# Row numbers of two expert pairs by TensorE, an earlier slot load, and one tile's statistics on VectorE

**Profile.** The page is one execution under the profiler, slowest core; times in us unless marked ns, Lnnn a source line. Parts: engine busy times, 40 slices in busy tenths (PEclk is TensorE's granted clock), DMA queues, the critical chain, the costliest instruction groups (busy, mean ns, idle before and its releaser), DMA issues.

```text
span 884.6 us, 13219 instructions
## 1 busy us (share of the span) xinstructions
PE 804.5 (91%) x5121; PEld 573.2 (65%) x5121; DVE 429.4 (49%) x1074; ACT 312.7 (35%) x783; POOL 155.6 (18%) x153
## 2 busy tenths in 40 slices
PE   5999899999989897999999999989899988788885
PEld 5999889999978796678888544786233323223342
DVE  4564487777675769787246425370011111111217
ACT  6883445444363248876431201200011101001015
POOL 0001435353013371100000000013211111211000
PEclk9999999999988799999999999999999999999998
DMA  9322111121062123774722492566999999999374
GB/s 329 94 83 75 58 49 49 49 56 42 2 249 78 53 94 109 234 258 156 287 96 96 159 424 86 197 280 256 422 368 427 422 424 425 419 425 421 143 258 191
DMA packets 35999, 184.42 MB, mean 208 GB/s; under 512 B 12028, under 2 KB 12684, under 8 KB 25377
## 3 DMA queue, kind: packets, MB, share of 16 engines
q1 hardware_dynamic: 27008, 161.44, 46.9%
q0 software_dynamic: 7744, 17.86, 5.9%
q10 hardware_dynamic: 1184, 4.26, 1.2%
HBM read 171.23 MB, written 20.77 MB: 217 GB/s over the span
## 4 chain that ended last, share of the span: by engine, by line
PE 65%; DMA 16%; DVE 8%; ACT 5%; issue 2%; SPq 2%; POOL 1%; POOLq 0%; ACTq 0%; DVEq 0%
PE bank L647 10%; PE bank L648 9%; PE bank L649 9%; PE bank L1124 8%; PE bank L640 7%; DMA x_f<-in_w_gu 5%; DMA y_f<-in_w_gu 5%; PE bank L1133 4%; PE bank L741 2%; PE bank L835 2%; DMA o_sssm<-y_f 2%; PE bank L867 1%; PE bank L775 1%; SPq L527 1%; PE bank L714 1%
## 5 line engine op out<-in xcount | busy, mean ns | idle before, releaser
L647 PE MATMUL bank<-r_r,w_r 128*128 128x268 f32 x416 | 124.8, 300 | 10.9 <-DVE w_r L1645 10.3
L648 PE MATMUL bank<-y_r,w_r 128*128 128x268 f32 x416 | 119.6, 287 | 0.0
L649 PE MATMUL bank<-r_r,w_r 128*128 128x268 f32 x416 | 119.5, 287 | 0.0
L1124 PE MATMUL bank<-x_f,r_f 128*64 128x512 f32 x224 | 89.5, 626 | 10.6 <-DMA y_f<-in_w_gu 6.1
L647 PEld LDWEIGHTS bank<-r_r,w_r 128*128 128x128 f32 x416 | 79.2, 190 | 13.0 <-DVE w_r L1645 10.3
L648 PEld LDWEIGHTS bank<-y_r,w_r 128*128 128x128 f32 x416 | 79.2, 190 | 1.7 <-issue 1.7
L649 PEld LDWEIGHTS bank<-r_r,w_r 128*128 128x128 f32 x416 | 79.0, 190 | 0.0
L648 PE MATMUL bank<-w_r,r_r 128*128 128x512 f32 x192 | 75.6, 394 | 0.0
L1124 PE MATMUL bank<-y_f,r_f 128*64 128x512 f32 x160 | 73.7, 615 | 1.6 <-DVE r_f L2171 0.9
L2174 DVE TENSOR_TENSOR y_f<-bank,y_f 128x256 f32<-128x256 f32 x17 | 7.2, 424 | 132.4 <-ACT y_f L1573 124.7
L647 PE MATMUL bank<-x_r,r_r 128*128 128x512 f32 x160 | 64.2, 401 | 3.7 <-DVE w_r L1961 2.1
(11 more groups left out here) (422 smaller groups left out, 1716.8 us busy)
## 6 DMA issues: line engine op xcount, KB each, us to landing
x_f<-in_w_gu SPq DMA_DIRECT2D x14, 2048.0 KB, 28.3
y_f<-in_w_gu SPq DMA_DIRECT2D x10, 2048.0 KB, 30.8
w_f<-in_w_d SPq DMA_DIRECT2D x19, 1024.0 KB, 27.3
w_f<-in_w_f SPq DMA_DIRECT2D x26, 512.0 KB, 3.6
w_f<-in_w_t SPq DMA_DIRECT2D x5, 2048.0 KB, 8.6
w_f<-in_w_gu SPq DMA_DIRECT2D x5, 2048.0 KB, 24.7
x_f<-in_w_d SPq DMA_DIRECT2D x10, 1024.0 KB, 31.7
r_f<-in_w_gu SPq DMA_DIRECT2D x4, 2048.0 KB, 28.9
```

Source lines behind the costliest of these rows:

```text
L647: pe.matmul(out, ah, bh, start=start, stop=False)
L648: pe.matmul(out, ah, bl, start=False, stop=False)
L649: return pe.matmul(out, al, bh, start=False, stop=stop)
L1124: ins = pe.matmul(out[half, :], XT[:, k, half], wgu[s][:, k, :], start=(k == 0), stop=(k == KC - 1))
```

**Starting point.**

| quantity | value |
|---|---|
| median of 3 runs | 885.94 us (883.3 to 888.77) |
| the profiled execution's own time | 886.33 us |
| its span | 884.6 us |
| mean granted TensorE clock | 0.969 |
| PE busy | 804.5 us (91%) |
| VectorE busy | 429.4 us (49%) |
| ScalarE busy | 312.7 us (35%) |
| bytes moved by DMA | 184.42 MB, mean 208 GB/s |

**Reference program.**

```python
g_sel = jnp.argmax(g_logits, axis=-1)                  # one of 4 groups
e_in  = jnp.take_along_axis(e_logits, g_sel[:, None, None], axis=1)[:, 0]
top_v, top_i = lax.top_k(e_in, TOP_K_IN_GROUP)         # 2 of its 8 experts
top_p = jax.nn.softmax(top_v, axis=-1) * g_w[:, None]
...
hid = silu(x @ w_gate[e]) * (x @ w_up[e])              # 1024 -> 256
y   = sum over the two chosen experts of  p_e * (hid @ w_down[e])
h   = LayerNorm(ALPHA * h + y) * ln2_g + ln2_b
```

**Change tried.** The pick by one-hot matrices is left for the first pair alone. For pairs 1 and 2, VectorE makes one-hot matrices in bfloat16 (`early`), and TensorE multiplies them with the row numbers within a tile and the tile's first row (`place`), which gives the token entry of each of the 128 rows; VectorE adds the two parts and doubles them, and GpSimd gathers X of both pairs after three of its ten scatters. Slot 6 is loaded after the first pick, ahead of the loop. Apart from that, the LayerNorm statistics of prompt tile 2 go from ScalarE (`stats(2)`) to VectorE (`combined(2)`), with ScalarE giving only the root.

```diff
-N_HOT = 2
+N_HOT = 1
+N_EARLY = 2
...
 def sp_experts(sp):
             load_gate_up(sp, 5)
             load_down(sp, 6)
+            sp.wait_ge(S["xtr_mm"], N_HOT)
+            sp.wait_ge(S["h1_out"], 16 * 2 * NT)
+            load_gate_up(sp, 6)
             for b in range(1, FIRST):
...
-                if b == 1:
-                    sp.wait_ge(S["xtr_mm"], N_HOT)
-                    sp.wait_ge(S["h1_out"], 16 * 2 * NT)
-                    load_gate_up(sp, 6)
                 sp.wait_ge(S["dn_mm"], b)
...
 def pe_experts(pe):
+            def early_rows():
+                pe.wait_ge(S["hot_dv"], 2 * NT)
+                for u in range(N_EARLY):
+                    ins = group(pe, pb[5][:, 2 * u:2 * u + 2],
+                                [(early[t][0:tile_rows(t), P * u:P * (u + 1)], place[0:tile_rows(t), t, :])
+                                 for t in range(NT)])
+                ins.then_inc(S["rk_mm"], 1)
...
             turn_main_x(0)
+            early_rows()
             pe.wait_ge(S["rt_dv"], 3)
...
 def act_final(act):
             act_root(act, NT + 1)
-            stats(2)
+            act_root(act, NT + 2)
             stats(3)
...
 def dve_route(v):
             v.wait_ge(S["rk_mm"], 1)
-            for u in range(N_HOT):
+            v.tensor_copy(place[:, :, 0], pk("iota_p").broadcast_to((P, NT)))
+            for t in range(NT):
+                v.memset(place[:, t, 1:2], float(row_cols(t)[0]))
+            for u in range(N_HOT + N_EARLY):
                 ins = v.tensor_scalar(iota_hot[:, P * u:P * (u + 1)], pb[5][:, 0:P], float(P * u - 1), None, ALU.add)
...
+            for t in range(NT):
+                link(v.tensor_scalar(early[t], iota_hot[:, N_HOT * P:], near[:, t:t + 1], None, ALU.is_equal))
+                v.scalar_tensor_tensor(early[t], iota_hot[:, N_HOT * P:], near[:, NT + t:NT + t + 1], early[t],
                                        ALU.is_equal, ALU.add).then_inc(S["hot_dv"], 1)
...
 def dve_experts(v):
             empty_x("xt_ev")
+            v.wait_ge(S["rk_mm"], 3)
+            dve_link[0](v.tensor_reduce(early_n, pb[5][:, 0:2 * N_EARLY].rearrange("p (u c) -> p u c", c=2), AX, ALU.add))
+            v.tensor_scalar(early_at, early_n, 2.0, None, ALU.mult).then_inc(S["hot_dv"], 1)
...
 def dve_final(v):
+            def combined(t):
+                n = NT + t
+                st, mv = lst[(n - 1) % 2], lmv[(n - 1) % 2]
+                for i, bank in enumerate(banks_of[t]):
+                    v.wait_ge(S["w_mm"], NT + 3 * (t - 2) + i + 1)
+                    ins = v.bn_stats(st[:, 6 * i:6 * i + 6], pb[bank][:, :])
+                link(ins)
+                link(v.bn_aggr(mv[:, 0:2], st))
+                v.tensor_scalar(mv[:, 2:3], mv[:, 1:2], LN_EPS, None, ALU.add).then_inc(S["lv_dv"], 1)
...
             sample_squares()
+            combined(2)
             finished(2, 1)
...
+        def pool_early(p):
+            p.wait_ge(S["none_pl"], 2)
+            p.wait_ge(S["hot_dv"], 2 * NT + 1)
+            p.wait_ge(S["h1_out"], 16 * 2 * NT)
+            for u in range(N_EARLY):
+                b = N_HOT + u
+                pool_gather(p, X[x_buffer(b)], early_at[:, u:u + 1], f"xs_in{x_buffer(b)}")
...
 def pool_route(p):
             for k in range(2):
                 for t in range(NT):
+                    if k == 0 and t == 3:
+                        pool_early(p)
...
 def pool_experts(p):
-            for b in (N_HOT, N_HOT + 1):
-                gather_pair(b, f"xs_in{x_buffer(b)}")
             for b in range(FIRST):
-                if b:
+                if b == 0:
+                    p.wait_ge(S["xtr_mm"], N_HOT + 1)
+                    gather_pair(N_HOT + N_EARLY, f"xs_in{x_buffer(N_HOT + N_EARLY)}")
+                else:
                     p.wait_ge(S["xtr_mm"], min(b + 2, FIRST))
```

More of the change, by code:

```diff
@@ L289, in build @@
         far, base = more(2 * NT), more(2 * NT)
-        near = cut(RX + 16384 + 2 * N_HOT * P, 2 * NT)
+        near = cut(RX + 17024, 2 * NT)
         thr8 = more(EPG)
@@ L307, in build @@
         wdn = [cut(b, DE // P, D) for _, b in slot_at]
-        hot = [*(cut(R1 + 2 * D + N_HOT * P * t, N_HOT * P) for t in range(NT - 1)), cut(RX + 16384, N_HOT * P)]
-        iota_hot = cut(RX + 16384 + N_HOT * P, N_HOT * P)
+        hot = [cut(R1 + 2 * D + N_HOT * P * t, N_HOT * P) for t in range(NT)]
+        iota_hot = cut(RX + 16640, (N_HOT + N_EARLY) * P)
+        early = [cut(R1 + N_EARLY * P // 2 * t, N_EARLY * P // 2).bitcast(BF16) for t in range(NT)]
+        place = cut(RX + 17034, NT).bitcast(BF16).rearrange("p (t c) -> p t c", c=2)
+        early_n = cut(RX + 17100, N_EARLY)
+        early_at = cut(RX + 17102, N_EARLY).bitcast(I32)
         X, XT = [cut(R1, D), cut(C1, D), cut(P, D)], cut(R1 + D, KC, P)
@@ L2140, in dve_route @@
             for t in range(NT):
-                link(v.tensor_scalar(hot[t], iota_hot, near[:, t:t + 1], None, ALU.is_equal))
-                v.scalar_tensor_tensor(hot[t], iota_hot, near[:, NT + t:NT + t + 1], hot[t],
+                link(v.tensor_scalar(hot[t], iota_hot[:, 0:N_HOT * P], near[:, t:t + 1], None, ALU.is_equal))
+                v.scalar_tensor_tensor(hot[t], iota_hot[:, 0:N_HOT * P], near[:, NT + t:NT + t + 1], hot[t],
+                                       ALU.is_equal, ALU.add).then_inc(S["hot_dv"], 1)
+            for t in range(NT):
+                link(v.tensor_scalar(early[t], iota_hot[:, N_HOT * P:], near[:, t:t + 1], None, ALU.is_equal))
+                v.scalar_tensor_tensor(early[t], iota_hot[:, N_HOT * P:], near[:, NT + t:NT + t + 1], early[t],
                                        ALU.is_equal, ALU.add).then_inc(S["hot_dv"], 1)
@@ L2263, in gathered @@
                 norm_stats(v, h, P, NT + t)
+            def combined(t):
[7 more added lines that the diff above has]
+                v.tensor_scalar(mv[:, 2:3], mv[:, 1:2], LN_EPS, None, ALU.add).then_inc(S["lv_dv"], 1)
             def finished(t, roots):
                 after = slice(2 * (t - 1) + 1, 2 * (t - 1) + 2)
-                v.wait_ge(S["lv_ac"], NT + 1 + roots)
+                mv = lmv[(NT + t - 1) % 2]
+                mean, sd = (mv[:, 0:1], mv[:, 2:3]) if t == 2 else (part_m[:, after], part_v[:, after])
+                if t > 2:
+                    v.wait_ge(S["lv_ac"], NT + 1 + roots)
                 for i, bank in enumerate(banks_of[t]):
                     half = slice(512 * i, 512 * (i + 1))
-                    ins = v.scalar_tensor_tensor(h1[:, t, half], pb[bank][:, :], part_m[:, after], lnr[:, 3, half],
-                                                 ALU.add, ALU.mult)
+                    ins = v.scalar_tensor_tensor(h1[:, t, half], pb[bank][:, :], mean, lnr[:, 3, half],
+                                                 ALU.subtract if t == 2 else ALU.add, ALU.mult)
                 link(ins)
-                link(v.reciprocal(part_r[:, after], part_v[:, after]))
+                if t == 2:
+                    v.wait_ge(S["lv_ac"], NT + 1 + roots)
+                link(v.reciprocal(part_r[:, after], sd))
                 v.scalar_tensor_tensor(h1[:, t, :], h1[:, t, :], part_r[:, after], lnr[:, 4, :], ALU.mult, ALU.add)\
@@ L2395, in pool_block_low, with pool_gather @@
              .then_inc(S["kx_pl"], 1)
+        def pool_gather(p, x, at, done, bound=2 * NTOKENS - 1):
+            p.indirect_dma_start(x, None, scr_h, bass.IndirectOffsetOnAxis(ap=at.bitcast(U32), axis=0),
+                                 bounds_check=bound, oob_is_err=False).then_inc(S[done], 16)
+        def pool_early(p):
[5 more added lines that the diff above has]
+                pool_gather(p, X[x_buffer(b)], early_at[:, u:u + 1], f"xs_in{x_buffer(b)}")
         def pool_route(p):
@@ L2419, in gather @@
             def gather(x, at, done, bound=last):
-                p.indirect_dma_start(x, None, scr_h, bass.IndirectOffsetOnAxis(ap=at.bitcast(U32), axis=0),
-                                     bounds_check=bound, oob_is_err=False).then_inc(S[done], 16)
+                pool_gather(p, x, at, done, bound)
             def scatter(at, y, done, bound=last):
```

**Forecast.** The weight stream was taken to set the pace where the change acts. From 885.94 us, 4.5 us of stream gain came off and 0.4 us for the second half was added: 881.8 us, range 877 to 887.

**After the run.** About level: a run takes 0.46% less time than it did.

The changed kernel takes 883.93 us (median of 20 runs, 876.75 to 889.23) where the kernel before, timed beside it, takes 888.39 us (20 runs, 883.0 to 893.43). The ratio is 0.9954, with a 95% interval of 0.9934 to 0.9974: about 4.1 us faster (the medians alone differ by 4.46 us), surely faster but by less than 1%. Ratios and intervals go by the fast runs alone, and of the 12 runs with TensorE's time put back one, of 897.25 us, was slow and is left out of its ratio. The single profiled executions differ less (886.12 us and 886.33 us, spans 884.4 and 884.6 us), so the two pages must be read stretch by stretch.

A forecast was written before the change was run, and what follows sets the result against it.

The forecast's parts named there:

- That the weight stream and not TensorE sets the pace: Expert pairs, 716 to 822 us: DMA engines always busy (share 1.01), TensorE 82.51 of 106 us; TensorE savings alone get lost.
- The forecast's sum for the stream: Weight stream: 5.0 us from the early slot 6 load, less 1.2 for the gather, about 0.7 from earlier releases: 4.5 us.
- the earlier releases: First expert pairs: TensorE comes out ahead and releases slots some microseconds earlier, giving the weight stream about 0.7 us.
- the window of the hole: Idle stretch of the weight stream, 596 to 604 us, DMA share 0.02; loading slot 6 there puts in 2.1 MB, 5.0 us.
- VectorE's longer route: Ahead of the first gate product: VectorE's route some 3.5 us longer, that product about 1.5 us later, row numbers some 6.
- The rival named, the fourth pair's late gather: Early gathers queue; the fourth pair's gather stalls TensorE 8 us more than the stream gained: 890 us; no chance of its own.
- The statistics on VectorE: At the kernel's end: root at about 871.0 us, ScalarE starts tile three's sums about 0.4 us later, costing 0.4 us.

**Why the prediction came out right, and what in it did not hold.**

The forecast was 881.8 us from 885.94, a gain of 4.1 us; measured is a ratio of 0.9954 (0.9934 to 0.9974), about 4.1 us. The direction and the mechanism held; that the sizes agree so closely is in part luck, as the traces show only about half of the gain in the weight stream, to which the forecast gave 4.5 us.

The main cause: the weight stream, which runs without gaps from some point on to the end of the experts, is further along when that stretch begins, because slot 6 is loaded into an idle stretch and the slots after it are released earlier. In the 70 us around the change the DMA engines idle for 4.3 us where they idled for 10.9 us. By 92 us after the load of slot 5 the queue of the weights has carried 26.91 MB where it had carried 25.92, 2.4 us at 420 GB/s, and TensorE's last wait for weights ends 2.1 us earlier after that load (247.39 for 249.51 us). The experts, from the load of slot 5 to the last gate product, take 266.9 us where they took 270.75 us; the other 1.7 us of this are a gate product that ran partly at the lower clock in the traced execution of the kernel before (8.79 us, against 7.09 us in the changed kernel). Neither part alone gave a gain: with the slot load put back the kernel took 1.0001 of the time before (0.9976 to 1.0026), and with filler products in place of the saved TensorE time 0.9996 (0.9961 to 1.0031), though the filler delayed the first two gate products by 3.9 and 4.5 us beyond the kernel before.

- That the weight stream and not TensorE sets the pace held: with the slot load put back TensorE was 10.2 us ahead by the third gate product, and nothing of that was left at the end; and in the changed kernel the DMA share is 1.00 from 716 to 822 us while TensorE is busy for 83.45 of 106 us.
- The forecast's sum for the stream failed, in its split and in its size. It gave 5.0 us to the slot load by itself, took off 1.2 us for the gather that replaces the second pick, and gave 0.7 us to the earlier releases. The runs show that these don't add: with the load early but TensorE held back by the filler the last wait for weights ended at 252.00 us after the load of slot 5, with the releases early but the load late at 251.46 us, both later than the 249.51 us before the change. A hole that is filled is won only if no new one opens before the stream closes for good: in the changed kernel the window of the hole idles for 7.6 us less, but the next one for 2.0 us more (share 0.75 after 0.95). What came through to the last wait is 2.1 us, where the sum had 4.5 us.
- VectorE's longer route was sized well: the first gate product starts 1.3 us later, counted from the load of slot 5 (forecast 1.5), and the first gather that needs the row numbers is issued 5.35 us later (forecast some 6; the fourth pair's own gather 3.95 us). What was missed is what the wait does to the clock. TensorE idled for 1.45 us ahead of the product, and the product then took 8.8 us instead of 7.1, since the granted clock of the 10 us window was 0.83 (1.00 before). The product so ended 3.0 us later, not 1.3.
- The rival named, the fourth pair's late gather, came true as a wait and not as a loss: TensorE waits 4.17 us for it at 636.93 us (the chain of waits goes through it), but the DMA share is 1.00 from 634 to 642 us, and no gap of the stream follows it.
- The statistics on VectorE were put at 0.4 us more; like pairs of traces give +0.1 and -0.2 us, and without them the change measured 0.996 (0.9932 to 0.9987). They make no difference that can be seen here. From the first combine product on, ScalarE starts tile three's sums after 7.13 us, against 7.02 us before: VectorE's two passes took 1.29 us (taken as 1.41) and came a little earlier.

The gather that is added shares the stream's engines: the bytes moved rise from 184.42 to 185.11 MB. The Trainium skill says in "DMA: Bandwidth & Descriptors", section "Issuing engines are not separate DMA queues", that transfers started by different engines run on the same 16 DMA engines and interleave; the traces agree, since GpSimd's gathers and SyncE's weights together give a share of 1.00 to 1.02, at 394 to 431 GB/s, from 42 us on.

What stays open: the stream accounts for 2.1 to 2.4 us of the 4.1 us, and the traces do not show where the rest of the measured gain comes from. The 1.7 us of lower clock belong to one execution of the kernel before; whether most of its executions lose them was not tried. In the profiled executions the last scatter of results took 4.43 us before and 6.33 us after, and 6.83 and 8.19 us with the slot load or the statistics put back. Together with the 1.55 us by which the changed kernel's trace is late already at the load of slot 5, that explains why the two spans (884.6 and 884.4 us) lie closer than the medians. Whether the change has a part in the scatter's time was not tried.

**What to carry to other kernels.**

Where a stream of weights is full to the end, ask how far along it is when its last gap before that stretch has closed: here an earlier load and earlier releases paid only together. Measure it as what the queue of the weights has carried by a fixed time after a common event ahead of the change (here 25.92 and 26.91 MB at 92 us). The moment of the last gap does not tell it (42 us with the slot load put back too, and no gain), and neither does idle DMA time alone, as added gathers count as busy (8.4 us of idling with the filler products, less than the 10.9 us before, and no gain). Compare stretches from that event, since the runs of this kernel scatter by some 12 us, and look whether a difference in a single trace is one of the granted clock. A wait of the compute engine inside a stretch with a DMA share of 1.00 need not cost anything: the 4.17 us here left no gap in the stream.

**What the hardware showed that was not expected.**

A short idle of TensorE cost more than itself. In the kernel before, an idle of 0.83 us ahead of the first gate product left the 512-column products at 0.59 us. In the changed kernel, and in the runs with the slot load or the statistics put back, an idle of 1.45 us behind ten very small products (3.09 us in the run with filler products) was followed by products of 1.06 us, the lower of the two clock levels by their ratio, for some 3 to 5 us; the granted clock of the 10 us window was 0.83 (0.66 with 3.09 us). After the 4.17 us wait for the fourth pair's gather, too, the turn of eight products took 1.95 us, against 1.09 us without a wait. The length of the idle alone does not decide it. In the kernel before, products of 1.06 us follow a wait of 1.55 us at 782.57 us; in the changed kernel products of 0.59 us follow a wait of 1.58 us at 782.15 us, and with the slot load put back they follow one of 3.10 us at 822.90 us.
